# A compression bias summed on VectorE instead of TensorE, and a key compression cut into four parts per round

### Which function is being tuned?

```python
def _nsa_compress(kf, w1, pe, w2):          # called for keys and for values
    ...
    sub = kf[:, :n_sub * NSA_CMP_STRIDE].reshape(b, n_sub, NSA_CMP_STRIDE, g, d)
    hid = 0.0
    for m in range(n_parts):                # 2 parts of 16 rows
        rows = slice(m * NSA_CMP_STRIDE, (m + 1) * NSA_CMP_STRIDE)
        part = jnp.einsum('bnpgd,pdh->bngh', sub + pe[rows][:, None, :], w1[rows])
        hid = hid + part[:, m:m + n_cmp]
    return jax.nn.gelu(hid) @ w2
```

### Which lines change?

The 64 one-column matmuls of round 7 go. In the output projections of two feed-forward blocks (the ones before and after the sliding-window attention) DVE first forms, slice by slice, `bias_part[:, h] = sum over pp of w1[:, pp, h] * pe[:, pp]`; at the end of the projection PE sums it over the partitions with two matmuls against a column of ones, and ACT copies the two columns out at the start of the next stage. The value weights `w1_v` are loaded piece by piece in the second block's weight stream, into the place of the key weights, instead of whole in the sliding-window stage. A key's compression is cut into four parts per round instead of eight, and their places in the round change.

```diff
 PAST_AT = 12800
-EVEN = tuple(range(0, 33, 4))
+QUARTERS = tuple(range(0, 33, 8))
 UNEVEN = (0, 2, 6, 11, 12, 16, 19, 21, 32)
...
                     sp_w1_k(sp, i, 2)
+                sp.dma_start(cmp_pe[:, :, :], A["cmp_pe"]).then_inc(cmp_landed, 16)
+                with sp.Fori(8, 11) as i:
+                    for c in range(2):
+                        sp_chunk(sp, n0 + c, i, 2)
+                return
+            if st["kind"] == "ffn_in" and st["ffn"] == 3:
+                sp.wait_ge(key_held, NB)
+                with sp.Fori(0, 8) as i:
+                    for c in range(2):
+                        sp_chunk(sp, n0 + c, i, 2)
+                    sp.dma_start(w1_v[:, bass.ds(2 * i, 2), :], A["cmp_w1"][:, 1, bass.ds(2 * i, 2), :]).then_inc(w1v_landed, 16)
                 with sp.Fori(8, 11) as i:
...
         w1_k = Space(W1_K, W1_K + 16 * 1024)("w1_k", [P, 16, 256])
-        w1_v = Space(XH_AT, XH_AT + 16 * 1024)("w1_v", [P, 16, 256])
+        w1_v = Space(W1_K, W1_K + 16 * 1024)("w1_v", [P, 16, 256])
+        bias_part = Space(PAGE_SLOTS + 4096, LIMIT)("bias_part", [P, 256])
         past_z = Space(PAST_Z, PAGE_SLOTS)("past_z", [P, 2, NB, P])
...
         bias_ready = sem("bias_ready")
+        bias_step = sem("bias_step")
         KEY_SLOT = (0, 6, 2, 3, 4, 5, 6, 6)
...
             sp.dma_start(w1_k[:, bass.ds(n * i, n), :], A["cmp_w1"][:, 0, bass.ds(n * i, n), :]).then_inc(w1k_landed, 16)
+
+        def dve_bias(dve, kv):
+            w1 = (w1_k, w1_v)[kv]
+            dve.wait_ge(cmp_landed, 16)
+            dve.wait_ge((w1k_landed, w1v_landed)[kv], 16 * 8)
+            if kv:
+                dve.wait_ge(bias_summed, 1)
+            for pp in range(16):
+                src, pe_of = w1[:, pp, :], cmp_pe[:, kv, pp:pp + 1]
+                if pp == 0:
+                    dve.tensor_scalar(bias_part[:, :], src, pe_of, None, ALU.mult).then_inc(bias_step, 1)
+                else:
+                    dve.wait_ge(bias_step, 16 * kv + pp)
+                    dve.scalar_tensor_tensor(out=bias_part[:, :], in0=src, scalar=pe_of, in1=bias_part[:, :], op0=ALU.mult, op1=ALU.add)\
+                        .then_inc(bias_step, 1)
+
+        def pe_bias(pe, kv):
+            pe.wait_ge(bias_step, 16 * kv + 16)
+            for ht in range(2):
+                mm = pe.matmul(bank[5][:, ht:ht + 1], bias_part[:, P * ht:P * ht + P], cst("ones")[:, 0:1], start=True, stop=True)
+            mm.then_inc(bias_summed, 1)
+
+        def act_bias(act, kv):
+            act.wait_ge(bias_summed, kv + 1)
+            act.activation(cmp_bias[:, kv, :], bank[5][:, 0:2], ACT.Copy).then_inc(bias_ready, 1)
 
...
         SWA_ROUND = (
-            ("next", 0, "scores mask"), ("next", 1, "scores"), (2, "hold"), (0, "past"), (0, "turn copies"), (1, "past"), (1, "turn"),
-            (2, "turn"), (2, "past"),
-            ("next", 0, "negate"), (0, "values"), (3, "past"), ("next", 2, "scores"), (4, "past"), ("next", 2, "relay"), (1, "copies"), ("next", 1, "mask"),
-            (1, "values"), (5, "past"), (6, "past"), ("next", 1, "negate"), (2, "copies"), ("next", 2, "mask"),
+            ("next", 0, "scores mask"), ("next", 1, "scores"), (2, "hold"), (0, "past"), (0, "turn copies"), (1, "turn"),
+            (2, "turn"), (1, "past"),
+            ("next", 0, "negate"), (0, "values"), ("next", 2, "scores"), (2, "past"), ("next", 2, "relay"), (1, "copies"), ("next", 1, "mask"),
+            (1, "values"), (3, "past"), ("next", 1, "negate"), (2, "copies"), ("next", 2, "mask"),
             (0, "outs"), ("next", 0, "exps"), ("next", 2, "negate"), (0, "remainder"), (1, "outs"),
             ("next", 0, "total"), ("next", 1, "exps"), ("next", 2, "exps"),
-            (2, "values"), (7, "past"), ("next", 0, "scale"), ("next", 1, "total"), ("next", 2, "total"), (2, "outs"),
+            (2, "values"), ("next", 0, "scale"), ("next", 1, "total"), ("next", 2, "total"), (2, "outs"),
             ("next", 1, "scale"), ("next", 2, "scale"), (1, "remainder"), (2, "remainder"))
...
                 sp_pages(sp, b, 0, KEY_SLOT[b])
-            sp.dma_start(cmp_pe[:, :, :], A["cmp_pe"]).then_inc(cmp_landed, 16)
             sp.dma_start(w2z[:, :, :, :, :], A["cmp_w2"]).then_inc(w2_landed, 16)
...
             sp_pages(sp, 6, 0, KEY_SLOT[6])
-            sp.wait_ge(relaid, 6)
-            sp.dma_start(w1_v[:, :, :], A["cmp_w1"][:, 1]).then_inc(w1v_landed, 16)
             sp.wait_ge(relaid, 7)
...
                         pe.wait_ge(key_held, b)
-                mm = compress(pe, bank[0], w1_k, b % 2, part, EVEN)
-                if part == PARTS - 1:
+                mm = compress(pe, bank[0], w1_k, b % 2, part, QUARTERS)
+                if part == len(QUARTERS) - 2:
                     mm.then_inc(key_made, 1)
-
-            def bias(part):
-                if part == 0:
-                    pe.wait_ge(key_held, NB)
-                    pe.wait_ge(cmp_landed, 16)
-                    pe.wait_ge(w1v_landed, 16)
-                k, at = part // 2, 8 * (part % 2)
-                w1, kv, ht = (w1_k, w1_v)[k // 2], k // 2, k % 2
-                for pp in range(at, at + 8):
-                    mm = pe.matmul(bank[0][:, k:k + 1], w1[:, pp, P * ht:P * ht + P], cmp_pe[:, kv, pp:pp + 1],
-                                   start=(pp == 0), stop=(pp == 15))
-                if part == PARTS - 1:
-                    mm.then_inc(bias_summed, 1)
 
...
                 pe.wait_ge(evacuated, st["g0"] + 9)
-                for part in range(PARTS // 2):
+                for part in range(2):
                     key(0, part)
             pe_in_turning(pe, st, swa_turns, between={1: turn_values}, fill=first_half)
-            for part in range(PARTS // 2, PARTS):
+            for part in range(2, 4):
                 key(0, part)
...
                     key(r + 1, part)
-                else:
-                    bias(part)
 
...
             pe.wait_ge(key_held, NB)
-            pe.wait_ge(bias_ready, 1)
 
...
             rounds(act, SWA_ROUND, dict(exps=exps, copies=copies, outs=outs, scale=scale, hold=hold))
-            act.wait_ge(bias_summed, 1)
-            act.activation(cmp_bias[:, :, :].rearrange("p k h -> p (k h)"), bank[0][:, 0:4], ACT.Copy).then_inc(bias_ready, 1)
             act.wait_ge(bias_ready, 1)
...
             pool.wait_ge(page_landed[0], 16 * NPAGES)
+            pool.wait_ge(bias_summed, 1)
             relay(pool, 0, 0)
...
 
+        bias_sum = [next(st for st in stages if st["kind"] == "ffn_out" and st["ffn"] == f) for f in (2, 3)]
+        bias_use = [stages[stages.index(st) + 1] for st in bias_sum]
+
         block = ctx.enter_context(nc.Block())
...
                 pe_stage[st["kind"]](pe, st)
+                if st in bias_sum:
+                    pe_bias(pe, bias_sum.index(st))
             pe_final(pe)
...
                     guard(act, st)
+                if st in bias_use:
+                    act_bias(act, bias_use.index(st))
                 act_stage[st["kind"]](act, st)
...
                     dve.wait_ge(rest_landed, 16 * CONST_PIECES)
+                if st in bias_sum:
+                    dve_bias(dve, bias_sum.index(st))
                 dve_stage[st["kind"]](dve, st)
...
 

```

### What did one profiled run look like?

One profiled execution on the slowest core, in us unless ns is written; L12 is line 12 of the kernel. 1 busy time (PEld: TensorE's weight loads), 2 busy tenths in 40 slices (PEclk: granted clock), 3 DMA queues, 4 the chain that ended last, 5 costly groups with the idle time before them and its releaser, 6 DMA issues. The chain is left out here.

```text
span 2596.3 us, 51103 instructions
## 1 busy us (share of the span) xinstructions
PE 2563.0 (99%) x17939; PEld 2509.3 (97%) x17939; DVE 1357.2 (52%) x2139; ACT 1297.7 (50%) x1982; POOL 826.4 (32%) x848
## 2 busy tenths in 40 slices
PE   8999999999999999999999999999999999999998
PEld 8999999999999899999999999999999997889998
DVE  5444564545545534554554476454544465655543
ACT  5553555536643344653564334663565336655652
POOL 5331343313322322332233244332233213323331
PEclk9999999999999998999999999999999999999999
DMA  4444334444444312444444343444444552224433
GB/s 176 167 147 154 129 135 156 146 154 162 161 151 174 102 51 99 157 151 146 149 147 151 144 156 135 159 145 146 146 153 146 186 193 68 73 73 152 155 138 109
DMA packets 81190, 366.30 MB, mean 141 GB/s; under 512 B 10466, under 2 KB 36770, under 8 KB 43810
## 3 DMA queue, kind: packets, MB, share of 16 engines
q1 hardware_dynamic: 80946, 360.78, 38.9%
q10 hardware_dynamic: 144, 4.19, 0.4%
HBM read 361.98 MB, written 4.92 MB: 141 GB/s over the span
## 5 line engine op out<-in xcount | busy, mean ns | idle before, releaser
L362 PE MATMUL bank<-x_hi,w_hi 128*128 128x320 f32 x3336 | 1036.9, 311 | 4.5 <-DVE w_lo L344 4.5
L362 PE MATMUL bank<-x_lo,w_hi 128*128 128x320 f32 x3336 | 1031.6, 309 | 0.0
L362 PE MATMUL bank<-x_hi,w_lo 128*128 128x320 f32 x3336 | 1031.4, 309 | 0.0
L335 ACT ACTIVATE w_hi<-w_raw 128x1024 fp32r<-128x1024 f32 (+1 forms) x641 | 657.9, 1037 | 731.9 <-PE bank L362 680.0
L344 DVE TENSOR_TENSOR w_lo<-w_raw,w_hi 128x1024 fp32r<-128x1024 f32 (+1 forms) x641 | 836.3, 1340 | 252.2 <-ACT w_hi L335 252.0
L362 PEld LDWEIGHTS bank<-x_hi,w_hi 128*128 128x128 f32 x3336 | 627.0, 188 | 7.4 <-DVE w_lo L344 5.0
L362 PEld LDWEIGHTS bank<-x_hi,w_lo 128*128 128x128 f32 x3336 | 626.9, 188 | 1.3
L362 PEld LDWEIGHTS bank<-x_lo,w_hi 128*128 128x128 f32 x3336 | 626.8, 188 | 0.0
L362 PE MATMUL bank<-h_hi,w_hi 128*128 128x320 f32 x1664 | 517.5, 311 | 7.0 <-POOL h_lo L876 5.3
L362 PE MATMUL bank<-h_hi,w_lo 128*128 128x320 f32 x1664 | 516.0, 310 | 0.0
L362 PE MATMUL bank<-h_lo,w_hi 128*128 128x320 f32 x1664 | 515.8, 310 | 0.0
(11 more groups left out here) (313 smaller groups left out, 1946.7 us busy)
## 6 DMA issues: line engine op xcount, KB each, us to landing
w_raw<-stream SPq DMA_DIRECT2D x289, 1024.0 KB, 4.8
w_raw<-stream SPq DMA_DIRECT2D x32, 768.0 KB, 4.1
page_slot<-pool_cmp SPq DMA_DIRECT2D x128, 64.0 KB, 1.8
n_sel<-pool_sel SPq DMA_DIRECT2D x64, 128.0 KB, 2.1
w_new<-cmp_w ACTq DMA_DIRECT2D x1, 4096.0 KB, 14.4
w_k<-cmp_w SPq DMA_DIRECT2D x8, 256.0 KB, 5.0
w_v<-cmp_w SPq DMA_DIRECT2D x1, 2048.0 KB, 7.8
const<-const SPq DMA_DIRECT2D x10, 147.0 KB, 4.7
```

What stands on the lines that cost most here:

```text
L335: act.activation(w_hi[:, (2 * n + half) % HALVES, 0:k, :], raw[:, n % RAW, 0:k, P * half:P * half + P], ACT.Copy).then_inc(hi_ready, 2 if ...
L362: mm = pe.matmul(acc, w[:, s, kk, :], a[:, k0 + kk, :], start=(first and kk == 0 and w is w_hi and a is act_hi), stop=(last and kk == k - ...
```

### What were the times without the change?

| what | value |
|---|---|
| median of three runs | 2596.09 us |
| the profiled execution: its own time / span of the trace | 2598.18 us / 2596.3 us |
| PE busy | 2563.0 us (99%) |
| PEld busy | 2509.3 us (97%) |
| DVE busy | 1357.2 us (52%) |
| ACT busy | 1297.7 us (50%) |
| POOL busy | 826.4 us (32%) |
| HBM traffic | 141 GB/s over the span |

### What happened to the run time?

New time over old: 0.9924, so faster.

The changed kernel takes 2578.55 us (median of four runs, 2578.24 to 2579.09). The kernel before took 2597.66 us (four runs, 2594.66 to 2602.16). The ratio is 0.9924, with a 95% interval of 0.9912 to 0.9935: about 19 us less. The profiled execution's span fell from 2596.3 to 2576.9 us, 19.4 us less.

The account below looks back on a forecast made before the run. PE, busy 99% of the span, was taken to bound the kernel. From 2596.1 us, minus 23.6 for the last round, plus 1 for added matmuls, came 2573.5 us; range 2567 to 2580 us, faster 0.96.

Parts of the forecast that it names:

- The last round bounds, and gives 23.6 us (5.5 us left): Last sliding-window round: without the one-column bias products, 29.1 us shrinks to an estimated 5.5 us chain, removing about 23.6 us.
- The following stretch stays slow, no gain: Output projection's start after the last round: a thin round may lower the clock too, so about 2 us stay lost.
- The rounds with four key parts take as long as with eight, within 3 us: Earlier sliding-window rounds: fewer issue gaps against about 0.3 us per round waiting for ACT's key copy; counted 0, within 3 us.
- DVE's sums cost PE nothing: Start of two projections: DVE sums 16 slices, 0.34 us per operation, about 7 us each time with waits; PE feels none.
- Two matmuls at each projection's end, 1 us in all: End of each of two projections: PE gains two short matmuls, costing about 1 us in all.
- The moved weight load is free: Two megabytes of weights move from the sliding-window stage into a feed-forward stream whose DMA has room; no cost counted.

### Why was the prediction nearly right, and where it was short?

The kernel went from 2597.66 to 2578.55 us, inside the forecast range. The main cause of the gain is that the last round of the sliding-window stage lost its 128 one-column matmuls: it went from 29.1 to 5.43 us. With the bias alone moved, and the keys left in eight parts, the kernel took 2572.27 us. So moving the bias is worth more than the whole gain, and the coarser key parts give about 6 us of it back.

- *The last round bounds, and gives 23.6 us (5.5 us left).* Right: it gave 23.7, with 5.43 us left. The prediction noted that the clock was low there but didn't say what that was worth. With the products kept but made 128 columns wide, the clock stayed at 1.00 and the span fell by 13.1 us; with the products gone and eight parts kept it fell by 25.5 us. So about half of what moving the bias gives is the clock and half the matmuls; the wide products also read other data, which no run changed alone.
- *The following stretch stays slow, no gain.* Nearly: the projection's start went from 0.90 to 0.93, which gave 0.9 us. The thin round itself ran at 1.00, and the clock fell just after it, as the prediction feared, to 0.53 from 971.4 to 975.0 us; before, the projection's first 5.4 us ran at 0.50.
- *The rounds with four key parts take as long as with eight, within 3 us.* This is the step that failed, a mis-sized term. Its first half, that fewer pieces save issue gaps, gave nothing: one round's key work takes 7.52 us in eight parts and 7.54 in four. Its second half named the right wait, for ACT's copy of the last key, at 0.3 us; it is 0.44. And it missed a second one: the third unit's transposes share a bank with the first's, and with no key part between them PE waits for ACT's copy, which makes 0.39 us. A piece put back at either place removed just that wait, and the round went from 12.76 to 12.32 or 12.37 us; with eight parts it is 11.92. Against the kernel before, the rounds up to the last cost 4.8 us by the prediction's mark of where the last round starts. That mark leaves the last part of the last key, and a wait behind it, in the rounds; with the bias gone and eight parts kept, the last round's chain hides them, so eight parts are worth 6.3 us.
- *DVE's sums cost PE nothing.* Right, though they take 9.2 us each instead of 7: a step took 485 ns, not the 0.34 us of the operation that the forecast took it from, and the first two twice as long. After the first sum DVE turns to its next split at 757.26 us, and PE is busy through. From its first product to where the two bias matmuls now stand, each of the two projections takes 77.44 us in both traces. The timeline of after on DVE at the start of the first of the two projections:

```profile
748.07 0.97 DVE L1098 TENSOR_SCALAR bias_part<-w_k,cmp_pe 128x256 f32<-128x256 f32 x1
749.07 8.27 DVE L1101 SCALAR_TENSOR_TENSOR bias_part<-w_k,cmp_pe,bias_part 128x256 f32<-128x256 f32 x15
757.26 1.82 DVE L355 TENSOR_TENSOR w_lo<-w_raw,w_hi 128x768 fp32r<-128x768 f32 x2
```

  Busy time by stretch of after, the start and the rest of that projection (stretch, length, then busy time and number of instructions of PE, PEld, DVE, ACT and POOL, PE's granted clock, the DMA share and GB/s):

```profile
744.00:764.00 20.00, 20.00 (x138) 20.00 (x137) 16.61 (x24) 6.27 (x8) 6.23 (x6) 1.00 0.33 123
764.00:822.00 58.00, 58.00 (x399) 58.00 (x397) 26.89 (x30) 20.52 (x24) 10.46 (x13) 1.00 0.45 161
```

- *Two matmuls at each projection's end, 1 us in all.* Right: 0.36 us between the last product of a projection and the next stage's first, and under 0.1 us behind it, twice.
- *The moved weight load is free.* Right: the block that now carries it takes 148.37 us from its norm to its projection in both traces.

The sum forecast 22.6 us less, to 2573.5 us; the traces show 19.4 us less. Of the 3.2 us between, the rounds took 4.8, and 0.9 in the projection, 0.5 elsewhere and 0.1 each in the last round and the bias matmuls came back. So the total lies in the range partly because small gains that were not forecast offset the rounds. The rest of the 5 us between 2573.5 and 2578.55 is the starting point: the sum went from 2596.1 us, and the traced execution of the kernel before took 2598.18.

The Trainium skill, page "TensorE: Matmul & The Clock Gate", section "Part 1: The HAM clock gate", gives two levels for this clock, 1.2 and 2.4 GHz, and lets recent activity choose between them. The trace agrees on the levels (0.50 and 1.00). The profile's busy share didn't show the fall: at the lower level PE was busy for 25.00 of 25.30 us with the last round's work, mostly one-column products, and for 5.39 of 5.40 us with the projection's products behind them.

### What carries over to other kernels?

Small filler on an engine is not only filler: each piece may stand in front of a wait, so before merging pieces, list for each place which copy or bank the next operation needs, and keep a piece there. Where PE is shown busy, read the granted clock beside it: here the clock fell to half during 128 one-column matmuls and stayed there for 5.4 us behind them. Moving them to an engine with room paid, and widening them saved time too, though the products of that run were not the bias. And price both halves of a change by themselves, since here one half hid the loss of the other.

### What did the runs show of the hardware?

One-column and 128-column products with new weights for each cost nearly the same at the full clock: 16 of them go from first weight load to the next operation's in 1.70 us (one column, in the kernel before, 959.77 to 961.47 us, ahead of the clock's fall) and 1.78 us (128 columns, with wide products, 960.29 to 962.07). So the 127 further columns cost about 0.005 us per matmul here, an estimate from those two.

The same DVE operation, a bias step that multiplies and adds, took 485 ns or twice that. DVE's bias operations of the first projection in after, by line (ns: shortest, median, longest; first and last start):

```profile
L1101 DVE SCALAR_TENSOR_TENSOR bias_part<-w_k,cmp_pe,bias_part x15: 485/485/981, 749.1 to 756.9; 128x256 f32<-128x256 f32 x15
...
L1098 DVE TENSOR_SCALAR bias_part<-w_k,cmp_pe x1: 971/971/971, 748.1 to 748.1; 128x256 f32<-128x256 f32 x1
```

The first step, which only multiplies, and the first that also adds are the long ones, 971 and 981 ns. They start at 748.07 and 749.07 us, while POOL runs this, in its timeline:

```profile
747.02 2.75 POOL L569 TENSOR_TENSOR h_lo<-h,h_hi 128x320 f32 x2
```

Of "SBUF — State Buffer", section "SBUF: two separate sides", the Trainium skill says that DVE and GpSimd lock one pair of ports against each other. The overlap here agrees, and so does that of the second projection (970 and 983 ns at 1159.71 and 1160.72 us, POOL's operations from 1158.67 to 1161.42). But no run took POOL's work away, so the cause stays argued.
